# A gated linear attention layer's last head: output-projection tiles between its closing pieces, and an operand scale from a bound

### What is the reference?

```python
o, S = gla_recurrence(q, k, v, g, s0, chunk)               # 4 heads
o = rmsnorm(o, onorm).reshape(B, L, GLA_VAL_DIM) * jax.nn.silu(gate)
x = x + o @ w_out                                          # w_out 2048 x 2048
...
kv = rmsnorm(x, norm_kv) @ w_kv                            # shared K and V
...
x = x + (swa(q, k, v) * jax.nn.silu(gate_b)) @ w_out_b     # window attention layer
```

### What does the change do?

Of the two units 24 and 25, the first three quarters of the k tiles (12 of 16 each, in four quarters of four) no longer all wait for the last head: heads 0 to 2 fill k tiles 0 to 11, head 3 fills 12 to 15. The scale of `O` is taken from the true squares of heads 0 to 2 and, for head 3, from the squares of its gates times `BOUND` times the norm's weight, so it is known before head 3's output. Unit 25's two columns collect in the PSUM buffer `XP[0]`. The totals of units 26 and 27 are made between the pieces, the statistics of both are moved up on ScalarE, the factors of units 24 to 26 are moved up on GpSimd, and the last head's state store is issued two weight units later.

```diff
+BOUND = 22.7
...
+            def outa_part(u, quarter):
+                if quarter == 0:
+                    if u == U_OUTA:
+                        for c in range(CT):
+                            pe.wait_ge(*freed(FIRST[u] + c - BANKS))
+                    else:
+                        pe.wait_ge(att_kept, NLEV * HEADS)
+                if quarter % 2 == 0:
+                    pe.wait_ge(w_ready, 2 * u + (2 if quarter else 1))
+                pe.wait_ge(oa_ready, quarter + 1)
+                for k in range(4 * quarter, 4 * quarter + 4):
+                    high, low = operands(u, k, 0, LIVE)
+                    for c in range(CT):
+                        ...
+                        mm(bank, w_high, high, start=first, stop=False, skip_group_check=True)
+                        mm(bank, w_high, low, start=False, stop=False, skip_group_check=True)
+                        last = mm(bank, w_low, high, start=False, stop=(k == NK - 1), skip_group_check=True)
...
+            def product_total():
+                pe.wait_ge(og_sum, len(OG_COLUMNS))
+                pe.wait_ge(w_step, 3 * (U_OUTA + 1) + 1)
+                for n, c in enumerate(OG_COLUMNS):
+                    last = mm(SP_[:, 1:2], ones[:], OSUM[:, c:c + 1], ...)
+                last.then_inc(og_total, 1)
...
+                        if h == HEADS - 1 and s == HEAD_JOBS - 2:
+                            total(U_OUTA + 1)
+                            product_total()
...
-            for s in range(6):
-                finish(HEADS - 1, s)
-            pe.wait_ge(og_sum, len(OG_SUMS))
-            ...
-            last.then_inc(og_total, 1)
-            for u in range(U_OUTA, U_KV):
+            head = HEADS - 1
+            rows(head, NF - 2)
+            rows(head, NF - 1)
+            outa_part(U_OUTA, 0)
+            history_state(head)
+            outa_part(U_OUTA, 1)
+            outputs(head, ((0,),))
+            outa_part(U_OUTA, 2)
+            outputs(head, ((1,),))
+            outa_part(U_OUTA + 1, 0)
+            pe.wait_ge(og_scale_step, 1)
+            total(U_OUTA + 2)
+            outputs(head, ((2, 3),))
+            outa_part(U_OUTA + 1, 1)
+            output_norm(head)
+            total(U_OUTA + 3)
+            window_state(head)
+            outa_part(U_OUTA + 1, 2)
+            outa_part(U_OUTA, 3)
+            outa_part(U_OUTA + 1, 3)
+            for u in range(U_OUTA + 2, U_KV):
                 for j in unit_jobs(u):
                     job(j)
-                    if j == FIRST[U_OUTA] + 1:
+                    if j == FIRST[U_OUTA + 2]:
                         sample_state(HEADS - 1)
...
 (ScalarE)
+            def gate_bounds():
+                act.wait_ge(w_stat, 2 * TURN[U_OUTA + 1] + 2)
+                for v in range(VT):
+                    act.wait_ge(*freed(HEAD_JOBS * (HEADS - 1) + GATE_AT[v]))
+                    x = O[:, VT * (HEADS - 1) + v, :]
+                    A(junk[:, v * LIVE:(v + 1) * LIVE], x, ACT.Square, scale=onorm_bound(v), accum_out=OSUM[:, 3 + v:4 + v]).then_inc(
+                        og_sum, 1)
...
+            product_high(0)
+            rows_keep(head, NF - 2)
+            rows_keep(head, NF - 1)
+            product_high(1)
+            product_high(2)
+            high(U_OUTA + 1)
+            state_keep(head)
+            stat(U_OUTA + 2)
+            stat(U_OUTA + 3)
+            output_square(head)
+            output_factor(head)
+            act.wait_ge(og_ready, HEADS)
+            product_high(3)
...
 (VectorE)
-            for s in range(5):
-                finish(HEADS - 1, s)
-            dve.wait_ge(og_total, 1)
-            scale_of(XP[1][:, 0:1], OG[:, 0:1], OG[:, 1:2], OG[:, 2:3], og_scale_step, 0)
-            ...
+            scale(U_OUTA + 1)
+            dve.wait_ge(og_total, 1)
+            scale_of(SP_[:, 1:2], OG[:, 0:1], OG[:, 1:2], OG[:, 2:3], og_scale_step, 0)
+            V.tensor_copy(OG[:, 6:7], OG[:, 1:2]).then_inc(og_scaled, 1)
+            finish(HEADS - 1, 0)
+            for c in range(3):
+                product_low(c)
+            split(U_OUTA + 1)
+            scale(U_OUTA + 2)
+            split(U_OUTA + 2, (0,))
+            output_gate(HEADS - 1)
+            product_low(3)
+            window_state(HEADS - 1)
...
 (SyncE)
-                elif u == U_OUTA + RAW:
+                elif u == U_OUTA + RAW + 2:
                     states_out(HEADS - 1)
...
 (GpSimd)
+            for u in range(U_OUTA, U_OUTA + 3):
+                product_factor(u)
             pool.wait_ge(og_ready, HEADS)
```

More of the change, by code:

```diff
@@ L218, in build @@
         CST = sb("CST", [P, max(b for _, b in where.values())])
-        VC = sb("VC", [P, NVEC + 2 * KV + 1])
+        VC = sb("VC", [P, NVEC + 2 * KV + 1 + VT])
         ones = sb("ones", [P, P])
@@ L226, in build @@
         XS = sb("XS", [P, 5, 3])
-        OSUM = sb("OSUM", [P, 4])
-        OG_SUMS = ((0, 2, 0), (2, 3, 1), (3, HEADS, 3))
+        OSUM = sb("OSUM", [P, 3 + VT])
+        OG_SUMS = ((0, 2, 0), (2, 3, 1))
+        OG_COLUMNS = (0, 1) + tuple(range(3, 3 + VT))
         OG = sb("OG", [P, 8])
@@ L312, in top_half, with onorm_bound @@
             return ap.bitcast(BF16).rearrange("p (n t) -> p n t", t=2)[:, :, 1]
+        def onorm_bound(v):
+            at = NVEC + 2 * KV + 1 + v
+            return VC[:, at:at + 1]
         def vec(name, n, p0=0, p1=P):
@@ L370, in build @@
         x1_in, sq1_step, sq1_total, rs1_step = sem("x1_in"), sem("sq1_step"), sem("sq1_total"), sem("rs1_step")
+        outa_half = sem("outa_half")
         xo_ready, rs_own_ready = sem("xo_ready"), sem("rs_own_ready")
@@ L391, in all_low, with bank_of @@
             engine.wait_ge(h_ready_dve, len(LOW_BY_DVE))
+        def bank_of(j):
+            if JOBS[j][0] == U_OUTA + 1:
+                return XP[0][:, JOBS[j][1] * LIVE:(JOBS[j][1] + 1) * LIVE]
+            return PB[j % BANKS][:, 0:LIVE]
         def blocks(ap, h):
@@ L515, in job @@
                 if j >= BANKS:
-                    pe.wait_ge(*freed(j - BANKS))
+                    pe.wait_ge(*freed(j - (2 * BANKS if u == U_OUTA + 2 else BANKS)))
                 if EARLY[u]:
@@ L524, in job @@
                         pe.wait_ge(w_ready, 2 * u + (2 if k else 1))
-                    if j == FIRST[U_OUTA] and k % 4 == 0:
-                        pe.wait_ge(oa_ready, k // 4 + 1)
                     high, low = operands(u, k, a, n)
@@ L533, in job @@
                 last.then_inc(proj_done, 1)
+            def outa_part(u, quarter):
[11 more added lines that the diff above has]
+                    for c in range(CT):
+                        bank, first = bank_of(FIRST[u] + c), k == 0 and (u == U_OUTA or c == 0)
+                        w_high = w_hi_t[:, u % 2, k, c * P:(c + 1) * P]
+                        w_low = w_lo_t[:, u % 2, k, c * P:(c + 1) * P]
+                        mm(bank, w_high, high, start=first, stop=False, skip_group_check=True)
+                        mm(bank, w_high, low, start=False, stop=False, skip_group_check=True)
+                        last = mm(bank, w_low, high, start=False, stop=(k == NK - 1), skip_group_check=True)
+                        if k == NK - 1:
+                            last.then_inc(proj_done, 1)
+                if (u, quarter) == (U_OUTA, 1):
+                    last.then_inc(outa_half, 1)
             def first_keys():
@@ L555, in unit_jobs @@
             def unit_jobs(u):
-                if u and u + 1 < U_B and u != U_KV:
+                if u and u + 1 < U_B and u not in (U_OUTA + 2, U_KV):
                     total(u + 1)
@@ L672, in history_state, with outputs @@
                     last.then_inc(hist_done, 1)
-            def outputs(h):
+            def outputs(h, pairs=((0, 1), (2, 3))):
                 pe.wait_ge(s_kept, KT * h + KT)
@@ L679, in outputs @@
                 pe.wait_ge(s0_in, 16 * (h + 1))
-                for pair in range(2):
-                    for v in (2 * pair, 2 * pair + 1):
+                for vs in pairs:
+                    for v in vs:
+                        pair = v // 2
                         base, cols = (v % 2) * LIVE, slice(v * P, (v + 1) * P)
@@ L692, in outputs @@
                                   skip_group_check=True)
-                    last.then_inc(o_done, 1)
+                    if v % 2:
+                        last.then_inc(o_done, 1)
             def output_norm(h):
@@ L717, in finish @@
                     (history_state, outputs, output_norm, window_state, sample_state)[s - 2](h)
+            def product_total():
+                pe.wait_ge(og_sum, len(OG_COLUMNS))
+                pe.wait_ge(w_step, 3 * (U_OUTA + 1) + 1)
+                for n, c in enumerate(OG_COLUMNS):
+                    last = mm(SP_[:, 1:2], ones[:], OSUM[:, c:c + 1], start=(n == 0), stop=(n == len(OG_COLUMNS) - 1))
+                last.then_inc(og_total, 1)
             first_jobs(3)
@@ L732, in _ @@
                             rows(h, FILL_AT[s])
```

(85 more changed lines are left out.)

### What did one profiled run look like?

One profiled execution on the slowest core, in us unless ns is written; L12 is line 12 of the kernel. 1 busy time (PEld: TensorE's weight loads), 2 busy tenths in 40 slices (PEclk: granted clock), 3 DMA queues, 4 the chain that ended last, 5 costly groups with the idle time before them and its releaser, 6 DMA issues.

```text
span 893.5 us, 19111 instructions; the slowest of 8 cores (863.6 to 893.5 us)
## 1 busy us (share of the span) xinstructions
PE 805.5 (90%) x8129; PEld 666.2 (75%) x8129; DVE 538.2 (60%) x756; ACT 592.4 (66%) x907; POOL 175.3 (20%) x130
## 2 busy tenths in 40 slices
PE   3779999999999999999999999898999698898686
PEld 1347888977778877678778688665999697677675
DVE  3894746323837321858241857007877877999787
ACT  4667696846585846585856585714667678788685
POOL 0680311110302010113110211001787210000000
PEclk9999898999998997999999999968888899999689
DMA  8906888483578581388571478632985667999960
GB/s 268 343 15 197 235 241 259 154 260 95 140 236 280 172 282 41 126 278 255 222 281 47 151 277 275 222 116 69 289 301 190 246 244 245 339 310 321 350 245 27
DMA packets 29812, 193.11 MB, mean 216 GB/s; under 512 B 3308, under 2 KB 5484, under 8 KB 7680
## 3 DMA queue, kind: packets, MB, share of 16 engines
q1 hardware_dynamic: 29312, 190.19, 63.7%
q0 software_dynamic: 416, 1.70, 0.7%
HBM read 186.46 MB, written 5.93 MB: 215 GB/s over the span
## 4 chain that ended last, share of the span: by engine, by line
PE 57%; DVE 17%; DMA 11%; issue 8%; ACT 5%; SPq 1%; POOL 0%; DVEq 0%; ACTq 0%
PE PB L530 12%; PE PB L531 12%; PE PB L532 12%; DMA raw<-in_w 10%; DVE w_lo_t L1313 9%; PE YP L671 2%; PE XP L641 2%; DVE AR L1335 2%; DMA AR<-in_xT 2%; PE YP L689 2%; PE T L479 2%; ACT w_hi_t L909 1%; PE YP L690 1%; PE XP L615 1%; DVE w_hi_t L1309 1%
## 5 line engine op out<-in xcount | busy, mean ns | idle before, releaser
L530 PE MATMUL PB<-H,w_hi_t 128*128 128x266 f16 (+1 forms) x1376 | 374.9, 272 | 7.5 <-ACT AR L957 4.7
L531 PE MATMUL PB<-H,w_hi_t 128*128 128x266 f16 (+1 forms) x1376 | 376.3, 273 | 0.0
L532 PE MATMUL PB<-H,w_lo_t 128*128 128x266 f16 (+1 forms) x1376 | 373.9, 272 | 0.0
L897 ACT ACTIVATE junk<-raw 128x2048 bf16<-128x2048 f32 x114 | 217.5, 1908 | 86.2 <-DMA raw<-in_w 83.2
L530 PEld LDWEIGHTS PB<-H,w_hi_t 128*128 128x128 f16 x1376 | 137.8, 100 | 29.5 <-issue 8.4
L1313 DVE SCALAR_TENSOR_TENSOR w_lo_t<-raw,SCL,w_hi_t 128x2048 f16<-128x2048 f32 x66 | 154.7, 2381 | 6.1 <-ACT w_hi_t L909 5.0
L532 PEld LDWEIGHTS PB<-H,w_lo_t 128*128 128x128 f16 x1376 | 139.0, 101 | 14.9
L531 PEld LDWEIGHTS PB<-H,w_hi_t 128*128 128x128 f16 x1376 | 138.0, 100 | 14.8
L1661 POOL TENSOR_SCALAR SCL<-SCL,XS 128x1 f32<-128x1 f32 x28 | 36.6, 1309 | 450.6 <-DVE SCL L1260 450.6
L909 ACT ACTIVATE w_hi_t<-raw,SCL 128x2048 f16<-128x2048 f32 x34 | 68.0, 2000 | 45.7 <-DVE SCL L1260 45.7
L506 PE MATMUL PB<-AR,w_hi_t 128*128 128x68 f16 x768 | 82.0, 199 | 12.3 <-DVE w_lo_t L1313 9.8
(11 more groups left out here) (237 smaller groups left out, 1240.6 us busy)
## 6 DMA issues: line engine op xcount, KB each, us to landing
raw<-in_w SPq DMA_DIRECT2D x144, 1024.0 KB, 9.7
H<-in_w SPq DMA_DIRECT2D x24, 1024.0 KB, 8.8
AR<-in_xT SPq DMA_DIRECT2D x4, 1064.0 KB, 12.3
AR<-in_s SPq DMA_DIRECT2D x4, 512.0 KB, 6.0
out_state_prompt<-AR SPq DMA_DIRECT2D x4, 512.0 KB, 9.8
out_state_sample<-AR SPq DMA_DIRECT2D x4, 512.0 KB, 10.5
AR<-in_xT SPq DMA_DIRECT2D x1, 1568.0 KB, 7.4
CST<-in_consts SPq DMA_DIRECT2D x1, 940.0 KB, 21.9
```

The costliest lines, as they stand in the source:

```text
L530: mm(bank, w_high, high, start=(k == 0), stop=False)
L531: mm(bank, w_high, low, start=False, stop=False)
L532: last = mm(bank, w_low, high, start=False, stop=(k == NK - 1))
L897: A(junk[:], x, ACT.Square, accum_out=sums).then_inc(w_stat, 1)
```

### What were the times without the change?

| | |
|---|---|
| time, median of 3 runs | 888.82 us (881.6 to 895.8) |
| the profiled execution | 895.5 us |
| its span, slowest core (2) | 893.5 us |
| spans of the 8 cores | 863.6 to 893.5 us |
| mean granted TensorE clock of the cores | 0.930 to 0.957 |
| busy on core 2: PE, DVE, ACT, POOL | 90%, 60%, 66%, 20% |
| HBM traffic over the span | 215 GB/s |

### What was predicted before the run?

TensorE was taken to set the end where the change acts. 7.4 + 7.3 - 2 - 1 + 1 is near 13 to 14 us, so 888.8 - 14 = 875 us, range 865 to 884.

### Faster or slower?

Change in run time: -1.5%.

The changed kernel took 877.1 us (median of 5 runs, 874.0 to 899.2), the kernel before 890.3 us in the same comparison: a ratio of 0.985, 95% interval 0.980 to 0.990, or 13 us. The prediction was 875 us.

A forecast was written before the change was run, and what follows sets the result against it.

The forecast's parts named there:

- 7.4 us of idle time: TensorE from 576 us to 635.4 us: idle 2.2 + 1.4 + 2.8 + 1.0 us, waits that moved k steps can fill.
- 7.3 us of low clock: Last head's pieces: 16 us at granted clock 0.50, TensorE busy 14.6 us; low clock costs about 7.3 us, expected mostly regained.
- 3 us of new costs: Set against the gain: 2 us for added squares, tiny products and queueing, about 1 us for a clock that still dips.
- 1 us for the weight stream: Stream at 1 GB/s from 588 to 604 us no longer stands behind the state store; counted as 1 us of gain.
- nothing changed behind it: What comes behind unit 25 is unchanged and should shift by the whole gain: 888.8 - 14 = 875 us.
- 2 us for longer queues: 2 us against the gain: four small squares on ScalarE, six or so tiny products, queueing on ScalarE and VectorE.
- 1 us for dips: About 1 us against the gain for a clock that still dips after the change.

### Why was the prediction right, and where its terms were wrong?

**The main cause is TensorE's granted clock.** Before, the last head's closing pieces, nearly all single-precision matmuls, ran alone. Some 11 to 18 us after the last head's last score matmul (on core 0 at 17.6 us, on the other seven at 11.2 to 13.7 us) the granted clock fell to 0.50, the lower level of 1.2 GHz, for 7 to 34 us in one piece, and of the 45 us behind that matmul 27.4 us in the mean of the cores ran at it. After, with 24 fp16 matmuls every few microseconds between the pieces, it is 1.3 us. From the last score matmul to the first matmul over the squares of the layer's result, the stretch of all that follows, the cores took 115.9 us before and 98.7 us after, and the low clock accounts for 18.2 us of the first and 1.4 us of the second. With the same fp16 parts put behind the pieces, and everything else of the change kept, the stretch was 114.5 us, the clock cost 16.1 us, and the kernel took as long as the one before (917.7 us both). With useless fp16 matmuls put between the pieces of the kernel before, the clock mostly stayed up, and the pieces with five such fillers took no longer than alone (33.3 against 34.4 us).

**The forecast and its sum.** The prediction was 875 us and a gain of 14 us, from 7.4 us of idle time, 7.3 us of low clock, 3 us of new costs and 1 us for the weight stream, all won by the end of unit 25, with nothing changed behind it. Measured are 877.1 us and 13 us. The direction and the time hold. In the profiled pair all 17.2 us were indeed won by unit 25's end (61.4 us of the stretch before, 44.2 us after), but half of the clock's part was missing from the sum, 12.6 us instead of 6.3. That the timed gain came so near to 14 us is in part luck: the profiled pair shows more.

**Idle time: right up to unit 25, and wrong behind it.** The prediction counted 7.4 us of waits, less 2 us for longer queues. Up to unit 25's end idle time fell from 6.9 to 1.9 us, which is 4.9 us by the unrounded means (after, the 16 us from 592 to 608 us on core 2 are busy throughout). The step that failed is that what lies behind unit 25 is unchanged. There idle time rose from 1.2 to 4.9 us, most of it one wait of 3.1 us: VectorE stood 2.25 us for the sample-state matmuls, then updated the state, and only then split the next weights, so TensorE waited for its bank. With that update moved behind unit 26's first column, idle over the whole stretch was 4.35 us instead of 6.8 and the stretch 95.8 us. So this order alone held back 2.9 us, 2.5 of it idle time. That this part of the stretch still took 54.5 us, as before, is chance as far as the runs show: the new waits and short falls of the clock (3.7 and 0.9 us) took back nearly all that a clock of 0.81 had cost there before (5.2 us) and did not cost after.

**The clock: right mechanism, term mis-sized.** It was read from one window of 16 us on one core, 7.3 us, less 1 us for dips. Up to unit 25's end it is 13.3 us before and 0.6 us after in the mean of the cores, so 12.6 us instead of 6.3. The low level lasts longer on three cores (34 us in one piece on cores 1, 3 and 4), and even on core 2 the two next windows showed clocks of 0.86 and 0.85 with 13.2 and 19.0 us of busy TensorE, another 4.7 us of loss that was left out.

From about unit 25 on cores 2 to 7 were granted 0.81 for 32 to 52 us besides. At 0.19 of TensorE's busy time in it that is 5.5 us in the mean. No core shows 0.81 after. Whether the change has a part in that is open: with the parts behind the pieces, cores 6 and 7 had it in this stretch and six had not, with the fillers four had it, and the same value comes and goes ahead of the last head too, where nothing was changed. Without it the profiled pair's gain of 17.2 us in the stretch would be 11.7 us; the 13 us of the timed runs lie between.

A check without any 0.81: cores 0 and 1 took 104.9 and 115.2 us before, with 13.7 and 37.6 us at the lower level in the stretch, and both 99.4 us after. The core whose clock fell least gained least.

**The weight stream.** Counted as 1 us of gain, for a stream that moved 1 GB/s while the store blocked it. In fact it is a condition: with the last head's state store put back ahead of unit 28's weights, and nothing else changed, the stretch was 105.2 us, as TensorE (7.4 us on core 5) waited for the statistics of those weights. In the old order TensorE shows no wait for such statistics there, though the same stream was blocked; unit 28 was needed later.

Busy time as the profile counts it does not decide on the clock: from 588 to 600 us of the kernel before, TensorE of core 2 is busy for 11.92 of 12 us with single-precision matmuls and the clock stays at 0.50 (busy us and instructions of PE, PEld, DVE, ACT, POOL; granted clock; DMA share; GB/s):

```profile
588.00:600.00 12.00, 11.92 (x36) 8.93 (x36) 0.00 (x0) 0.53 (x2) 0.00 (x0) 0.50 0.01 1
```

The Trainium skill, "TensorE: Matmul & The Clock Gate", section "What's actually happening", says that a gate passes half or all of the clock's pulses by how busy the array has been. The two levels agree with the traces (0.50 and 1.00); where its "busy" is read as the profile's busy share, the row above speaks against it, and the row decides. What in the pieces makes the clock fall, their precision, their small shapes or the waits among them, no run here tells apart.

### What carries over to other kernels?

When a stretch of small single-precision matmuls runs alone and the profile shows its clock at 0.50, price it on every core, and see whether fp16 work that has to be done anyway can stand between its pieces; here that order alone was worth 14 to 16 us of a 115 us stretch, while filled waits brought 4.9 us and 3.7 us of new ones came behind them. After such a move look at the queues that serve it: a store ahead of a weight load cost 6.5 us, and an update ahead of a split 2.9 us. Compare kernels by a stretch with fixed marks on all cores, not by one window of one core.

### What did the runs show of the hardware that was not expected?

- A TensorE that is 99% busy with single-precision matmuls (36 of them in 12 us) was not granted its full clock. With the fp16 parts put behind the pieces, the clock was back on six cores about when those parts began, some 40 us after the last score matmul. But fp16 work is not needed for that: on two cores of that run it was back some 4 us earlier, and in the kernel before on five cores ahead of the end of the pieces. Core 5 before, over eight single-precision matmuls of 128x512 and 64x512:

```profile
590.40:594.50 4.10, 4.10 (x8) 1.11 (x8) 2.40 (x5) 1.54 (x3) 0.47 (x1) 1.00 0.00 0
```

- Useless fp16 matmuls can be free: with five groups of 24 among the pieces, the pieces ended 1.1 us earlier than without them. The stretch as a whole, with a sixth group, was still no shorter (117.0 against 115.9 us).
- A third value of the granted clock, 0.81, appeared on some cores, for about 5 to 150 us of their time ahead of the last head and for 32 to 71 us behind it. The Trainium skill, "TensorE: Matmul & The Clock Gate", section "Seeing it yourself", tells of a limiter that takes a whole die to 13/16 (81%) of the clock under dense matmuls on three of its cores. The value agrees. The extent does not, and the measurement decides: in the kernel before, cores 2 and 3 had it for about 50 us from the last score matmul to the squares of the layer's result while cores 0 and 1 of the same die had none.
